# Four norm banks regrouped and signalled tile by tile, in a two-block transformer kernel on one Trainium2 core

**Trace summary.** One profiled execution on the slowest core, in us unless ns is written; L12 is line 12 of the kernel. 1 busy time (PEld: TensorE's weight loads), 2 busy tenths in 40 slices (PEclk: granted clock), 3 DMA queues, 4 the chain that ended last, 5 costly groups with the idle time before them and its releaser, 6 DMA issues.

```text
span 2230.9 us, 33382 instructions
## 1 busy us (share of the span) xinstructions
PE 2154.9 (97%) x13908; PEld 1933.2 (87%) x13908; DVE 1413.7 (63%) x1866; ACT 1110.4 (50%) x1757; POOL 60.6 (3%) x40
## 2 busy tenths in 40 slices
PE   8999999999999999999999999899999999989999
PEld 8798888998979788999899988689989998868998
DVE  5456568777454657878766565565566556566555
ACT  5247625444425744444555553555555555355454
POOL 0100000000020000000001000000000100000000
PEclk9999999998999999999899998899999999889999
DMA  7352268885443227988455532145546454214553
GB/s 263 117 185 95 76 255 314 362 348 212 170 148 136 95 78 273 380 326 357 164 195 183 182 126 86 64 152 178 184 150 206 168 192 148 79 73 132 173 187 132
DMA packets 56165, 409.54 MB, mean 184 GB/s; under 512 B 6608, under 2 KB 6992, under 8 KB 7888
## 3 DMA queue, kind: packets, MB, share of 16 engines
q1 hardware_dynamic: 46512, 330.20, 41.8%
q10 hardware_dynamic: 9504, 77.21, 8.7%
HBM read 406.34 MB, written 1.05 MB: 183 GB/s over the span
## 4 chain that ended last, share of the span: by engine, by line
PE 90%; DVE 5%; ACT 3%; issue 1%; DMA 0%; POOL 0%; DVEq 0%; ACTq 0%; SPq 0%; POOLq 0%
PE bank L555 25%; PE bank L556 24%; PE bank L557 24%; PE bank L959 4%; PE bank L1034 1%; PE bank L1684 1%; PE bank L844 1%; DVE weights_low L388 1%; PE bank L892 1%; PE bank L803 1%; PE bank L904 1%; PE bank L824 1%; ACT scratch L452 1%; DVE work L513 0%; ACT weights_high L377 0%
## 5 line engine op out<-in xcount | busy, mean ns | idle before, releaser
L388 DVE TENSOR_TENSOR weights_low<-raw_weights,weights_high 128x1024 fp32r<-128x1024 f32 x584 | 700.2, 1240 | 454.7 <-ACT weights_high L377 453.1
L555 PE MATMUL bank<-h_high,weights_high 128*128 128x256 f32 x2944 | 858.5, 292 | 18.1 <-DVE h_low L524 12.5
L556 PE MATMUL bank<-h_low,weights_high 128*128 128x256 f32 x2944 | 845.2, 287 | 0.0
L557 PE MATMUL bank<-h_high,weights_low 128*128 128x256 f32 x2944 | 844.8, 287 | 0.0
L377 ACT ACTIVATE weights_high<-raw_weights 128x1024 fp32r<-128x1024 f32 x292 | 309.0, 1058 | 725.6 <-PE bank L557 680.4
L555 PEld LDWEIGHTS bank<-h_high,weights_high 128*128 128x128 f32 x2944 | 577.7, 196 | 36.6 <-DVE work L513 14.2
L556 PEld LDWEIGHTS bank<-h_low,weights_high 128*128 128x128 f32 x2944 | 578.1, 196 | 3.9 <-issue 1.9
L557 PEld LDWEIGHTS bank<-h_high,weights_low 128*128 128x128 f32 x2944 | 577.3, 196 | 0.0
L378 ACT ACTIVATE weights_high<-raw_weights 128x1024 fp32r<-128x1024 f32 x292 | 305.2, 1045 | 0.0
L555 PE MATMUL bank<-weights_high,hidden_high 128*128 128x512 f32 x608 | 237.6, 391 | 2.4 <-DVE weights_low L388 2.4
L556 PE MATMUL bank<-weights_low,hidden_high 128*128 128x512 f32 x608 | 237.4, 390 | 0.0
(11 more groups left out here) (275 smaller groups left out, 2082.3 us busy)
## 6 DMA issues: line engine op xcount, KB each, us to landing
raw_weights<-in_stream SPq DMA_DIRECT2D x310, 1024.0 KB, 4.9
work<-in_ada ACTq DMA_DIRECT2D x64, 1152.0 KB, 9.6
consts<-in_consts SPq DMA_DIRECT2D x1, 2048.0 KB, 12.5
work<-in_row ACTq DMA_DIRECT2D x2, 836.0 KB, 4.5
x<-in_x SPq DMA_DIRECT2D x1, 1024.0 KB, 4.9
out_x<-x SPq DMA_DIRECT2D x4, 256.0 KB, 2.0
gain_row<-in_final SPq DMA_DIRECT2D x1, 512.0 KB, 13.3
vec<-in_vec SPq DMA_DIRECT2D x1, 169.0 KB, 12.5
```

Source lines behind the costliest of these rows:

```text
L388: dve.tensor_tensor(low[:, c], raw[:, c], high[:, c].bitcast(F32), ALU.subtract).then_inc(m.raw_done[plan.index[name] % RAW], 1)
L555: pe.matmul(out, aH, bH, start=start, stop=False, skip_group_check=True)
L556: pe.matmul(out, aH, bL, start=False, stop=False, skip_group_check=True)
L557: return pe.matmul(out, aL, bH, start=False, stop=stop, skip_group_check=True)
```

**Timings so far.**

- median of 3 runs: 2230.89 us (2228.21 to 2233.25)
- the profiled execution: 2232.9 us, its span 2230.9 us
- PE matmul busy: 2154.9 us, 97% of the span
- DVE, ACT busy: 1413.7 us (63%), 1110.4 us (50%)
- mean granted TensorE clock: 0.961 of full speed

**Reference program.**

```python
def rmsnorm(x, g):
    xf = x.astype(jnp.float32)
    y = xf * lax.rsqrt(jnp.mean(xf * xf, axis=-1, keepdims=True) + EPS)
    return (y * g.astype(jnp.float32)).astype(x.dtype)

def _modulate(xn, shift, scale):
    return xn * (1 + scale[:, None, :]) + shift[:, None, :]
```

**Modification.** The bank layout of a norm becomes t % 4: bank b holds tiles b and b + 4. ACT and DVE give a signal for every tile (`temp_ready`, `hH_ready`, `h_ready`) instead of every pair, DVE's order is temp 0, temp 1, low 0, temp 2, low 1, ..., with the weights' half split after low 3. All norm groups are of a new kind H: a norm's bank b counts as freed when `low` of tile b + 4 has given its signal. The first chunk waits for each k tile's `h_ready` and takes both feature tiles of a k tile in turn. The transposes of the second token tile go in the order 0, 4, 1, 5, 2, 6, 3, 7.

```diff
-    [(f"n1_{b}", "V") for b in range(4)] + [("cq01", "A"), ("cq2kv0", "A"), ...
+    [(f"n1_{b}", "H") for b in range(4)] + [("cq01", "A"), ("cq2kv0", "A"), ...
...
+        self.norm_banks = {f"n{k + 1}_{b}": (k, b) for k in range(3) for b in range(4) if f"n{k + 1}_{b}" in names}
...
     def wait_freed(self, eng, plan, name):
 
+        if name in plan.norm_banks:
+            k, b = plan.norm_banks[name]
+            eng.wait_ge(self["h_ready"], plan.at("h_ready", 8 * k + b + 5))
+            return
         e, n = plan.freed[name]
...
 def pe_norm(pe, m, plan, s, name, mods=None):
 
+    for b in range(4):
+        pe_begin(pe, m, plan, f"{name}_{b}")
     for tt in range(2):
-        for b in range(4):
-            if tt == 0:
-                pe_begin(pe, m, plan, f"{name}_{b}")
-            if b % 2 == 0:
-                pe.wait_ge(m["xn_ready"], m.at("xn_ready", 4 * s + 2 * tt + b // 2 + 1))
-            for t in (2 * b, 2 * b + 1):
-                at = (t % 2) * T + tt * P
-                mm = pe.transpose(m.bank(plan, f"{name}_{b}")[:, at:at + P], h_temp(m)[:, tt * D + t * P:tt * D + t * P + P],
-                                  m.const("ident"))
-            if tt == 1:
-                mm.then_inc(m.bank_full[plan.group[f"{name}_{b}"] % 4], 1)
+        for n, t in enumerate(range(KT) if tt == 0 else (0, 4, 1, 5, 2, 6, 3, 7)):
+            pe.wait_ge(m["xn_ready"], m.at("xn_ready", 4 * s + 2 * tt + t // 4 + 1))
+            at = t // 4 * T + tt * P
+            mm = pe.transpose(m.bank(plan, f"{name}_{t % 4}")[:, at:at + P], h_temp(m)[:, tt * D + t * P:tt * D + t * P + P],
+                              m.const("ident"))
+            if tt == 1 and n % 2 == 1:
+                mm.then_inc(m.bank_full[plan.group[f"{name}_{t % 4}"] % 4], 1)
...
+    for t in range(KT):
+        c = slice(t * T, (t + 1) * T)
+        if gain is None:
+            act.wait_ge(m["temp_ready"], m.at("temp_ready", 8 * k + t + 1))
+            act.activation(m.hH[:, c], modulated(m, t), ACT.Copy).then_inc(m["hH_ready"], 1)
+            continue
+        if t < 4:
+            m.wait_full(act, plan, f"{name}_{t}")
         else:
-            m.wait_freed(act, plan, f"{name}_{b}")
...
+            act.wait_ge(m["h_ready"], m.at("h_ready", 8 * k + t - 3))
+        act.activation(m.hH[:, c], normed(m, plan, name, t), ACT.Copy, scale=gain(t)).then_inc(m["hH_ready"], 1)
...
+    def temp(t):
+        if t < 4:
+            m.wait_full(dve, plan, f"{name}_{t}")
+        ins = dve.tensor_scalar(modulated(m, t), normed(m, plan, name, t), gain(t), shift(t), ALU.mult, ALU.add)
+        ins.then_inc(m["temp_ready"], 1)
+
+    def low(t):
+        dve.wait_ge(m["hH_ready"], m.at("hH_ready", 8 * k + t + 1))
+        c = slice(t * T, (t + 1) * T)
+        if shift is None:
+            ins = dve.scalar_tensor_tensor(m.hL[:, c], normed(m, plan, name, t), gain(t), m.hH[:, c].bitcast(F32), ALU.mult, ALU.subtract)
+        else:
+            ins = dve.tensor_tensor(m.hL[:, c], modulated(m, t), m.hH[:, c].bitcast(F32), ALU.subtract)
+        ins.then_inc(m["h_ready"], 1)
+
+    if shift is not None:
         temp(0)
...
+    for t in range(KT):
+        if shift is not None and t < KT - 1:
+            temp(t + 1)
+        low(t)
+        if t == 3 and weights is not None:
+            split_low_half(dve, m, plan, weights, 1)
...
     m.wait_split_first(pe, plan, name)
+    order = [(ft, kt) for ft in range(2) for kt in range(4)] if h_wait is None else [(ft, kt) for kt in range(4) for ft in range(2)]
     for part in range(2):
         if part == 1:
             m.wait_split(pe, plan, name)
-        for ft in range(2):
+        for ft, k in order:
+            kt = 4 * part + k
             out = m.bank(plan, name)[:, ft * T:(ft + 1) * T]
...
+            if h_wait is not None and ft == 0:
+                pe.wait_ge(m["h_ready"], m.at("h_ready", 8 * (int(h_wait[1]) - 1) + kt + 1))
```

More of the change, by code:

```diff
@@ L73 @@
 GROUPS1 = (
-    [(f"n1_{b}", "V") for b in range(4)] + [("cq01", "A"), ("cq2kv0", "A"), ("kv1pe", "A"), ("rq0", "A"), ("rq1", "A"), ("rk0", "A"), ("rk1", "A"),
+    [(f"n1_{b}", "H") for b in range(4)] + [("cq01", "A"), ("cq2kv0", "A"), ("kv1pe", "A"), ("rq0", "A"), ("rq1", "A"), ("rk0", "A"), ("rk1", "A"),
      ("nc", "A"), ("bq0", "A"), ("bq1", "A"), ("bk0", "A")] + [(f"rsw{g}", "V") for g in range(4)] + [("psw", "V"), ("bk1", "A")]
@@ L81 @@
     + [("yv0", "A"), ("yv1", "A")] + [(f"b0_{j}", "V") for j in range(4)] + [(f"b2_{j}", "V") for j in range(4)]
-    + [(f"wo{j}", "X") for j in range(4)] + [(f"n2_{b}", "V") for b in range(4)]
+    + [(f"wo{j}", "X") for j in range(4)] + [(f"n2_{b}", "H") for b in range(4)]
 )
@@ L103 @@
 GROUPS2 = (
-    [(f"n1_{b}", "V") for b in range(4)] + ffn_groups(1) + [(f"n2_{b}", "V") for b in range(4)]
+    [(f"n1_{b}", "H") for b in range(4)] + ffn_groups(1) + [(f"n2_{b}", "H") for b in range(4)]
     + [(n, "A") for n in ("dq", "dk", "dv", "sdq", "sdk")]
@@ L108 @@
     + [(f"mo{j}", "X") for j in range(4)]
-    + [(f"n3_{b}", "V") for b in range(4)] + ffn_groups(2)
+    + [(f"n3_{b}", "H") for b in range(4)] + ffn_groups(2)
 )
@@ L163, in __init__ @@
         self.freed = {}
-        count = {"A": 0, "V": 0, "X": x_before}
+        count = {"A": 0, "V": 0, "X": x_before, "H": 0}
         for n, e in groups:
@@ L181 @@
     1: {"a_mla": 8, "a_ret": 8, "a_sb": 8, "comb_ready": 4, "cos_done": 9, "cqn_ready": 5, "csq_ready": 3, "down_used": 17,
[L182 to L186, removed]
+         "gate_ready": 12, "hH_ready": 16, "h_ready": 16, "key_rope_ready": 1, "latent_rstd": 1, "mix_high": 4, "mix_low": 4,
+         "mla_exp": 16, "mla_masked": 8, "mla_p": 16, "mla_rope_ready": 4, "mla_top": 8, "pv_done": 24, "rg_exp": 2,
+         "rg_log": 2, "rope_ready": 4, "rstd_ready": 4, "sb_l": 8, "sb_ln": 8, "sb_summed": 8, "sb_w": 8, "sb_z": 8,
+         "scored": 24, "softplus_done": 14, "sum_ready": 4, "turned": 8, "uH_ready": 16, "uL_ready": 16, "u_ready": 16,
+         "x_ready": 8, "xn_ready": 8, "y_copied": 12, "y_ready": 2, "yrstd_ready": 2, "ysq_ready": 2},
     "final": {"rstd_ready": 2, "x_ready": 4, "xn_ready": 4},
@@ L189 @@
          "conv_step": 34, "diag_ready": 3, "down_used": 22, "fgate_exp": 22, "fgate_log": 22, "fox_l": 1, "fox_lf": 1,
-         "gelu_act": 4, "gelu_vec": 6, "gv_ready": 2, "hH_ready": 24, "h_ready": 12, "lam_exp": 1, "lam_sum": 1, "ln_rstd": 1,
+         "gelu_act": 4, "gelu_vec": 6, "gv_ready": 2, "hH_ready": 24, "h_ready": 24, "lam_exp": 1, "lam_sum": 1, "ln_rstd": 1,
          "ln_stat": 1, "mix_high": 4, "mix_low": 4, "o_ready": 6, "o_sq": 2, "p_ready": 8, "pad_zero": 1, "pv_done": 8,
-         "rstd_ready": 6, "scored": 12, "soft_exp": 24, "softplus_done": 26, "sum_ready": 8, "top": 12, "turned": 8,
-         "uH_ready": 22, "uL_ready": 22, "ws_ready": 1, "x_added": 12, "x_ready": 12, "xn_ready": 12, "y_copied": 4,
-         "z_ready": 4, "z_rstd": 5, "z_sq": 4},
+         "rstd_ready": 6, "scored": 12, "soft_exp": 24, "softplus_done": 26, "sum_ready": 8, "temp_ready": 24, "top": 12,
+         "turned": 8, "uH_ready": 22, "uL_ready": 22, "ws_ready": 1, "x_added": 12, "x_ready": 12, "xn_ready": 12,
+         "y_copied": 4, "z_ready": 4, "z_rstd": 5, "z_sq": 4},
 }
@@ L231 @@
 SIGNALS = (
-    "angle_ready", "trig_ready", "cond_exp", "cond_ready", "ada_last",
+    "angle_ready", "trig_ready", "temp_ready", "cond_exp", "cond_ready", "ada_last",
     "a_copied", "a_mla", "a_ret", "a_sb", "act_step", "comb_ready", "conv_done", "conv_exp", "conv_normed",
@@ L482, in pe_norm, with normed @@
         if mods is not None:
             pe_mod_last(pe, m, mods, tt)
+def normed(m, plan, name, t):
+    return m.bank(plan, f"{name}_{t % 4}")[:, t // 4 * T:(t // 4 + 1) * T]
 def norm_high(act, m, plan, k, name, gain):
-    for b in range(4):
-        if gain is not None:
-            m.wait_full(act, plan, f"{name}_{b}")
-        else:
-            m.wait_freed(act, plan, f"{name}_{b}")
[L493 to L499, removed]
+    for t in range(KT):
[6 more added lines that the diff above has]
+            m.wait_full(act, plan, f"{name}_{t}")
+        else:
+            act.wait_ge(m["h_ready"], m.at("h_ready", 8 * k + t - 3))
+        act.activation(m.hH[:, c], normed(m, plan, name, t), ACT.Copy, scale=gain(t)).then_inc(m["hH_ready"], 1)
@@ L506, in norm_low @@
 def norm_low(dve, m, plan, k, name, gain, shift, weights=None):
[L509 to L533, removed]
-        temp(0)
[L535 to L541, removed]
+    def temp(t):
[3 more added lines that the diff above has]
+        ins.then_inc(m["temp_ready"], 1)
@@ L557, in three, with pe_tile @@
     return pe.matmul(out, aL, bH, start=False, stop=stop, skip_group_check=True)
-def pe_tile(pe, m, plan, name, ft, h_wait=None):
+def pe_tile(pe, m, plan, name, ft):
     if ft == 0:
@@ L569, in pe_tile @@
             m.wait_split(pe, plan, name)
[L570 to L574, removed]
         c = slice(kt * 256 + ft * P, kt * 256 + ft * P + P)
```

(8 more changed lines are left out.)

**After the run.** Run time went up by 0.65%.

The changed kernel took 2246.89 us (median of 4 runs, 2242.56 to 2250.16) against 2232.07 for the kernel before (4 runs): ratio 1.0065, interval 1.0038 to 1.0091. In five more rounds the same program gave 1.0072 (1.0056 to 1.0089). It is slower by some 15 us; 2251.8 was forecast, with 2241 to 2261 as range.

A forecast was written before the change was run, and what follows sets the result against it. PE was taken to bound the kernel (90% of the chain). Starts 21.7 us later, chunks -3.0 + 0.7 + 1.5, make 20.9 on a median of 2230.9: forecast 2251.8 us, range 2241 to 2261.

The forecast's parts named there:

- The start: First chunk behind each norm: PE waits for the fifth tile's `low`, so it starts later, 21.7 us in all.
- T0: In a norm, the start of `temp` 0; the forecast put `low` 0 of a modulated norm 1.09 us after it.
- The split ahead of T0: Modulated n1 and n2: DVE's own split sets T0, so the later bank costs nothing; up to 0.17 without that cover.
- the other half split ahead of PE: Modulated n1 and n2: the half split between `low` 3 and `low` 4 adds 1.14 us before PE's start.
- The cover in the second layer's n1: Plain n1, second layer: 18 one-column matmuls keep PE busy, so the start moves 0; some 2 us without this cover.
- the local sum: Starts and chunk lengths added over the ten norms: 20.9 us later, since the edit touches nothing outside the norms.
- The chunk: First chunk's length: modulated 8.3 us, middle of 7.59 and 9.01, as holes close; -3.0, first n1 +0.7, n2 +1.5.
- The sum's short end: All norms with the short chunks (modulated 7.59, n2 6.10): a total of 14.7 us later.
- The advice on the ramp: Skill page: ramp under 1% of a typical kernel, don't fit slow matmuls; then only the starts count, 21.7 us.
- Tile by tile works: Rival, faster: PE begins first chunks at the first tile's `low`; about -11 us, 2220; chance 0.05.
- Swallowed: Rival: half the delay is taken up by PE's later waits in mixers or behind weight buffers; +9, 2240; chance 0.09.
- Tile steps cost more: Rival: waits add some 0.1 us a tile on DVE and ACT, clock falls in n2; +32, 2263; chance 0.07.

The follow-up runs named there:

- free banks: The changed kernel with the norms' transposes in banks 4 to 7 and the late modulation columns in bank 3; 0.9933 to the kernel before, 2218.53 us.

**Why the forecast held, and which term was mis-sized.**

**The start: right in place and cause.** In every norm whose start the forecast moved, the chunk starts at once behind the fifth `low`. As time from the first L465 of the norm to PE (L470 in the changed kernel), worked out from the rows of both timelines: later by 2.08 in both n3 (forecast 2.27), by 3.03 in the four with a split (3.24), by 0.94 in the two n2 (1.1), by 1.8 in the first n1 (1.95). The sum of these nine is 20.0 us against 21.7. The excess is in the hops: `low` 0 stands at T0 + 1.02 and not 1.09, a tile costs 0.79 and not 0.80, and PE follows the fifth `low` within 0.05 to 0.06 where 0.15 was taken over from the pairs. The split ahead of T0 did hide the later bank, as said: from the first L465 to T0 it is 3.43 us in the n2 of both profiles, where n3, without that cover, went from 2.71 to 2.89 (+0.18, forecast 0.17). And the other half split ahead of PE costs 1.13 (T0 + 5.78 less T0 + 4.65), as forecast.

**The cover in the second layer's n1: mis-sized.** The forecast put this start at 0, because PE is busy with one-column matmuls until then. That busy time was a matter of the clock. Windows of PE in the kernel before, then in the changed one:

```profile
546.00:550.00 4.00, 4.00 (x24) 0.58 0.01 4
550.00:553.80 3.80, 3.80 (x20) 0.50 0.00 0
```

```profile
545.50:548.00 2.50, 2.50 (x25) 1.00 0.03 7
548.00:551.50 3.50, 2.30 (x22) 1.00 0.00 0
```

At 2.4 GHz the columns are done early; PE then waited 1.23 us for the fifth `low` and still started 2.06 us earlier than in the profile of before (7.66 against 9.72 after the first L465). In the profiles of the other kernels this start stood between 7.1 and 7.7 or near 9.7, and kernels with the same wait there stood on both sides, so the edit doesn't explain it. The granted clock goes with it in all ten profiles: from 1.5 us after the first L465 to PE's start it was 0.56 or 0.57 in the five near 9.7 and 0.77 to 1.00 in the five others. It is no gain of the change. It is the largest single part of the miss: 2.1 of the local sum's 4.6 us.

**The chunk: near in size, but not for the reason given.** The modulated chunks took 8.83, 7.81, 7.86, 8.00, 8.84 and 8.01 us, 8.2 on average where 8.3 was the middle of the bounds. The forecast put the saving down to holes that close, with the first n1's 7.59 as a chunk without one. They did close, but they had been small: in the n3 of the earlier trace rows the starts of PE's matmuls stand some 0.2 us further apart around the second pair than the clock asks for, and the largest stop, in the n1 of the earlier trace rows, was 0.54. The rest is the clock. In that n3 28 matmuls ran at 1.2 GHz before, in the changed kernel 19:

```profile
2045.90:2050.10 4.20, 4.16 (x19) 0.50 0.00 0
```

At about 0.21 us a matmul at 1.2 GHz and 0.12 at 2.4 GHz, nine fewer at the lower level are 0.8 of the 1.00 us. (The first n1 was short because, by its matmuls' starts, only some 15 ran at the lower level.) The two chunks of 8.83 and 8.84 had 28 at the lower level again, so this part of the saving varies from norm to norm, and that the average met the middle of the bounds is luck. The n2 took 6.12 and 8.00, on average 7.06 against 6.85, but 8.00 lies outside the bounds given, 6.10 to 7.59. The first n1 stayed at 7.50, where 8.3 had been taken. In all the chunks of the ten norms gave back 1.6 us, where the forecast had 0.8. (The sum's short end, 14.7, should have read some 14.4: six chunks of 7.59 give back 7.2, not 6.9.)

Taken together the ten places cost 17.9 (the 20.0 less 2.1) - 1.6 = 16.3 us in the profiled execution, against 20.9 forecast. The measured 1.0065 and 1.0072 of 2232 are 14.5 and 16.1. The span of that one profile grew by only 9.5, because stretches between the norms, which hold no edited line, came out some 7 us shorter in it. The largest part, 4.3 us, is the first mixer of the second block: from the first L465 of n2 to that of n3 it took 171.27 us before and 168.83 after, though the chunk behind its n2 ended 1.9 us later in the latter. Behind that chunk PE ran the same 826 matmuls in both, at a mean granted clock of 0.89 before and 0.93 after, so this part goes with the clock. The changed kernel's runs spread over 8 us. What is left in the medians was not taken apart further.

**The advice on the ramp.** The sum without the clock was 21.7, with it 20.9; both are above the 16.3. The Trainium skill's page "TensorE: Matmul & The Clock Gate" (Part 1: The HAM clock gate) advises not to fit to a count of slow matmuls. This trace agrees: the two n2 are the same code, and one chunk took 6.12, the other 8.00.

**The rivals.** *Tile by tile works* was decided at the point named, whether the bank is free before the fifth `low`: it is not. Once it is (free banks), PE starts at T0 + 1.60 and the kernel takes 2218.5, next to the T0 + 1.65 and the 2220 worked out for that rival. *Swallowed* did not come: in the second block's first feed-forward the chunk ended 3.35 us later after the norm (18.80 us after the first L465 instead of 15.45), and the next norm began 3.35 later (204.47 instead of 201.12). In five of the ten stretches, from the start of a norm to the next or to the end, the later end of the chunk was passed on to within 0.05 us. *Tile steps cost more* did not come either; DVE's tile took 0.79.

**What to carry to other kernels.**

When work is cut into finer pieces with a signal each, look for the coarsest wait that stands ahead of the consumer's first instruction; here it was the reuse of an output buffer, whose release had moved from the second piece to the fifth because the pieces had been dealt out differently over the buffers. Free a buffer at its last reader, not at the end of the step that the reader belongs to, and better still put the producer's scratch where the consumer doesn't write. An engine whose clock falls when it stands still can be kept working while it waits; here that raised the clock of the chunk behind an n3, but what it brought the whole kernel is not clear of the noise, and in the plain norms the extra work delayed the start.

**What was not expected of the hardware.**

The granted clock of the same stretch differs between executions and kernels that don't touch it, and moves the time of a stage by microseconds: the 18 one-column matmuls (one-column L1046 before, L1035 after) took 3.84 us and 2.07 us as rows of two profiles. Twenty useless transposes around a norm were enough to keep the clock up in the chunk behind an n3: 48 matmuls in 6.00 us after them, where 48 without them took 7.20, the first 4.2 us of it at PEclk 0.56.
